# Packed norm of the differential output, and its products ahead of the latent branch's

## The chip, the cores and the metric

One Trainium2 chip, one of its cores. A core has a matrix engine (PE, TensorE), three elementwise engines (DVE = VectorE, ACT = ScalarE, POOL = GpSimd) and queues that move data between memory and the on-chip buffer; SP (SyncE) issues most of those transfers. Each engine runs its own list of instructions in order and waits on semaphores for the others. The metric is the device time of one execution in microseconds (us), as the median of several runs.

## What is computed

Two transformer blocks over 256 tokens of width 1024, all in float32. The second block has two layers; each layer begins with a mixer of two attention branches, and only this mixer matters here:

```python
def _diff_attention(q, k, v, ...):          # 8 heads, head width 128
    ...
    o = jnp.concatenate(outs, axis=1)
    o = _rmsnorm(o, subln_g) * (1.0 - lam_init)      # per token and head, over 128 values
    return o.reshape(B, S, H * DIFF_V_DIM)

def _mixer(h, ...):
    ...
    o_a = _diff_attention(...)               # differential branch, width 1024
    o_b = _mla(...)                          # latent branch, width 512
    g = jax.nn.sigmoid(gl + b_gate)
    g_a, g_b = g[..., :D_MODEL], g[..., D_MODEL:]
    m = g_a * (o_a @ w_branch_diff) + g_b * (o_b @ w_branch_mla)
    return m @ w_out
```

`_rmsnorm` multiplies by 1/sqrt(mean of squares + 1e-5) and a gain. After the mixer come a layer norm and, in layer 0, a dense feed-forward; in layer 1, a mixture of 8 experts.

## The kernel before

Activations of the mixer are held with channels on the 128 partitions and 256 tokens along the free axis, 8 channel tiles for width 1024. The differential branch's output is `OA` (8 tiles, one per head, since a head is 128 wide), the latent branch's is `OB` (4 tiles). `QD` and `KDF` are 8-tile buffers that are free again by the time of interest. PSUM has 8 banks of 128 x 512 values; `next_bank()` hands them out in rotation, `fill` makes PE wait until a bank's previous content was read (`free`), `full` makes the reader wait for the products, and `drained` waits until a bank was read. Weights come as slabs of at most 2 MB through a ring of 4 slots; SP issues each load in the order of the list `stream` (line 245) as soon as the load four places earlier was released.

Each engine's order in the mixer is written out by hand, once for both layers `l` (0 and 1): `pe_mixer2` (line 2100), `act_mixer2` (2291), `dve_mixer2` (2387). What matters is the second half, from the gate product `g2(0)` on:

- PE (lines 2243 to 2279): `g2(0)`; `diff_turn(3)`, `mla_scores(0)`, `diff_out(3)`; `g2(1)`; `mla_turn(0)`, `mla_scores(1)`, `mla_out(0)`; `g2(2)`; the four products "dn" of a 128 x 128 matrix of ones with the squares in `QD` (2255), which give the sum of squares of each head and token in all 128 rows alike, one bank for two heads; `mla_turn(1)`; `g2(3)` in two pieces around `mla_out(1)`; the latent branch's products "bm" (weights `bmla`, lines 2262 to 2265, 32 matmuls); a wait for `oa_stages` 4 l + 4 (2266); the differential branch's products "bd" (weights `bdiff`, two slabs, 64 matmuls, 2267 to 2272); a transpose of the side input; the output product (line 1676, `pe_out`). `g2(n)` is a quarter of the gate projection, done as seven products of half-size blocks (`pe_gate_seven`, line 1798 is its matmul); POOL prepares sums of the weights for it (`pool_gate_sums`, lines 1766 to 1772).
- ACT (2365 to 2378): the sigmoids of gate quarter 0 (`g2(0)`, line 2315), then `diff_out(3)` (two copies out of PSUM, 2320 and 2322), the exponentials of the latent branch's first four heads (2287), the squares of `OA` into `QD` (2370), sigmoids 1, `mla_out(0)` (copies of the transposed weights, 2327, then of the output, 2329), exponentials of the second four heads, sigmoids 2, `mla_out(1)`, the square root of the whole `QD` (128 x 2048, line 2377), sigmoids 3. The exponential, the sigmoid and the square root need different function tables; a switch shows as ACT_TABLE_LOAD.
- DVE (2500 to 2525): combines the seven gate products (`gate(n, bank)`, lines 1817 to 1829), the latent branch's softmax around that (`mla_weights`, 2461: scores, maxima, then two pieces of `gate` while ACT takes the exponentials, then the reciprocal and the scaling 2479), the mean of squares from the "dn" banks into `QD` (2510, four times 128 x 512), then, once ACT has taken the root, the reciprocal of the whole `QD` (2517), `OA` times it (2519), gain (2520), and at last `dve_merge` (1682): gate times "bm", then gate times "bd", and their sum, bank by bank.

Two helpers already used in the first block appear in the change: `head_sums` (line 720) multiplies by a 128 x 32 stationary matrix, four times into the four 32-row bands of one bank; `head_spread` (line 727) multiplies one 32-row band by the 32 x 128 matrix `pick`, which copies a row of the band to all 128 output rows.

Of the kernel before, what the change touches and what calls it, by code (L numbers as in the profile page):

```python
# [36 lines left out]
ALU = mybir.AluOpType  # L37
# [140 lines left out]
def two_blocks(nc, dram, out):  # L178

    with ExitStack() as ctx:  # L180
# [5 lines left out]
        def named(name):  # L186
            if name not in sem:
                sem[name] = ctx.enter_context(nc.semaphore(name))
            return sem[name]
# [53 lines left out]
        stream.append(("ffn", "ffn2", U_DENSE))  # L243
        for l in range(DEPTH_2):
            for name, n in (("lat_", 0), ("latr_", 0), ("dqk_", 0), ("dv_", 0), ("dqk_", 1), ("dv_", 1), ("dqk_", 2), ("uq_", 0),
                            ("dqk_", 3), ("ukv_", 0), ("g2_", 0), ("g2_", 1), ("g2_", 2), ("g2_", 3), ("bmla_", 0),
                            ("bdiff_", 0), ("bdiff_", 1), ("out2_", 0), ("out2_", 1)):
                stream.append(((f"{name}{l}", n), dram[f"{name}{l}"][n], dram[f"{name}{l}"].shape[2]))
                if name == "g2_":
                    stream.append(((f"g2sum_{l}", n), None, 0))  # L250
            if l == 0:
                slabs("pleproj_0")
                slabs("plegate_0")
                stream.append(("ffn", "dense", U_DENSE))
            else:
                slabs("pleproj_1")
                stream.append((("plegate_1", 0), dram["plegate_1"][0], dram["plegate_1"].shape[2]))
                stream.append(("experts", "experts", N_EXPERTS * U_EXPERT))
# [15 lines left out]
        def fill(pe, key, bank):  # L274

            if turns[bank]:
                pe.wait_ge(psum_free[bank], turns[bank])
            turns[bank] += 1
            job[key] = bank, turns[bank], fillings[bank] + 1
            return PS[bank]  # L280

        def filled(ins, key):
            ins.then_inc(psum_full[job[key][0]], 1)
            fillings[job[key][0]] += 1
# [14 lines left out]
        def slab(pe, key):  # L299
            load = first_load[key]  # L300
            pe.wait_ge(slot_loaded[load % SLOTS], 16 * (load // SLOTS + 1))
            return slot[load % SLOTS]

        def released(key, by):
            last_reader[first_load[key]] = psum_full[job[by][0]], job[by][2]
# [425 lines left out]
        def next_bank():  # L731
            rotation[0] = (rotation[0] + 1) % 8
            return rotation[0]
# [1003 lines left out]
        X_SUM = xflat.rearrange("p (q k s) -> p q k s", q=4, k=4)  # L1737
        G_PART = ff[:, 2:4, :].rearrange("p n (u g s) -> p (n u) g s", u=2, g=2)

        def gate_sums(l, n):  # L1740

            load = first_load[f"g2sum_{l}", n]
            return load, [slot[load % SLOTS][:, 1024 * i:1024 * (i + 1)].rearrange("p (k g c) -> p k g c", k=4, g=2)
                          for i in range(4)]
# [347 lines left out]

        def pool_extras(pool, l):

            pool.wait_ge(named("oa_stages"), 4 * l + 1)
            pool.dma_start(PLE_TM, dram["ple"][l]).then_inc(named("ple_loaded"), 16)
            if l == 1:
                pool.dma_start(ROUTER, dram["router"]).then_inc(named("router_loaded"), 16)

        def pe_mixer2(pe, l):  # L2100
# [148 lines left out]
            mla_scores(1)  # L2249
            mla_out(0)  # L2250
            g2(2)
            pe.wait_ge(named("oa_stages"), 4 * l + 1)
            for b in range(4):
                ps = fill(pe, ("dn", l, b), next_bank())
                filled(pe.matmul(ps[:, :], ones, QD[:, 2 * b:2 * b + 2, :], start=True, stop=True), ("dn", l, b))
            mla_turn(1)
            pe_gate_seven(pe, l, 3, SEVEN[0:4])
            mla_out(1)
            pe_gate_seven(pe, l, 3, SEVEN[4:7])
            for g in range(2):  # L2260
                drained(pe, ("mo", l, g))
            w = slab(pe, (f"bmla_{l}", 0))
            for b in range(0, 8, 2):
                product_cm(pe, ("bm", l, b), next_bank(), w, 1024, [(b * P, P), ((b + 1) * P, P)], OB, 4)
            released((f"bmla_{l}", 0), ("bm", l, 6))
            pe.wait_ge(named("oa_stages"), 4 * l + 4)
            for s in range(2):
                w = slab(pe, (f"bdiff_{l}", s))
                for j in range(2):
                    product_cm(pe, ("bd", l, 4 * s + 2 * j), next_bank(), w, 512,  # L2270
                               [(2 * j * P, P), ((2 * j + 1) * P, P)], OA, KD)
                released((f"bdiff_{l}", s), ("bd", l, 4 * s + 2))
            pe.wait_ge(named("ple_loaded"), 16 * (l + 1))
            ps = fill(pe, ("pleT", l), next_bank())
            for k in range(2):
# [15 lines left out]
        def act_mixer2(act, ch, l):  # L2291
# [29 lines left out]
                ps = full(act, ("do", l, a))  # L2321
                free(act.copy(OA[:, 2 * a:2 * a + 2, :], ps[:, :].rearrange("p (k s) -> p k s", s=S)), ("do", l, a))

            def mla_out(g):
                for b in (0, 2):
                    ps = full(act, ("mt", l, g, b))
                    free(act.copy(PT2.rearrange("p h b s -> p (h b s)")[:, b * 512:(b + 1) * 512], ps[:, :]), ("mt", l, g, b))
                ps = full(act, ("mo", l, g))
                free(act.copy(OB[:, 2 * g:2 * g + 2, :], ps[:, :].rearrange("p (k s) -> p k s", s=S)), ("mo", l, g))

# [31 lines left out]
            for t in range(T):  # L2362
                ps = full(act, ("uv", l, t))
                free(act.copy(VM[:, t, :], ps[:, :]), ("uv", l, t))
            g2(0)
            diff_out(3)
            act_softmax(act, l, "mla", 0, 12 * l + 8)
            for a in range(4):
                drained(act, ("do", l, a))
            act.activation(QD, OA, ACT.Square).then_inc(named("oa_stages"), 1)  # L2370
            g2(1)
            mla_out(0)
            act_softmax(act, l, "mla", 1, 12 * l + 10)
            g2(2)
            mla_out(1)
            act.wait_ge(named("oa_stages"), 4 * l + 2)
            act.activation(QD, QD, ACT.Sqrt).then_inc(named("oa_stages"), 1)
            g2(3)

        def dve_row_max(dve, ch, t, g):  # L2380

# [5 lines left out]
        def dve_mixer2(dve, ch, l):  # L2387
# [112 lines left out]
            diff_weights(3)  # L2500
            gate(0, 0, 1, 2, 3)
            diff_turned(3)
            mla_weights(0, lambda: gate(1, 0, 1))
            gate(1, 2, 3)
            mla_turned(0)
            mla_weights(1, lambda: gate(2, 0, 1))
            gate(2, 2, 3)
            for b in range(4):
                ps = full(dve, ("dn", l, b))
                free(v.tensor_scalar(QD[:, 2 * b:2 * b + 2, :], ps[:, :].rearrange("p (k s) -> p k s", s=S), 1.0 / P, EPS,  # L2510
                                     ALU.mult, ALU.add), ("dn", l, b))
                drained(dve, ("dn", l, b))
            dve.sem_inc(named("oa_stages"), 1)
            mla_turned(1)
            gate(3, 0, 1)
            dve.wait_ge(named("oa_stages"), 4 * l + 3)
            ch.step(v.reciprocal(QD, QD))  # L2517
            init = 0.8 - 0.6 * math.exp(-0.3 * l)
            ch.step(v.tensor_tensor(OA, OA, QD, ALU.mult))
            v.tensor_scalar(OA, OA, col(f"subln{l}"), 1.0 - init, ALU.mult, ALU.mult).then_inc(named("oa_stages"), 1)  # L2520
            gate(3, 2, 3)
            dve.wait_ge(named("gates_ready"), 4 * (l + 1))
            dve_merge(dve, ch, ("bm", l), ("bd", l), gates2, KDF, QD, (8, 0))
            ps = full(dve, ("pleT", l))
            free(v.tensor_copy(PLE_CM, ps[:, :].rearrange("p (k s) -> p k s", s=S)), ("pleT", l))

# [883 lines left out]
```

## Time and profile before

| | us |
|---|---|
| median of 3 runs | 2604.66 (2604.38 to 2609.56) |
| the profiled execution | 2605.08 |
| its span (first to last instruction) | 2603.1 |
| outside the span | 1.98 |
| PE busy in the span | 2518.7 (97%) |
| DVE / ACT / POOL busy | 1002.7 / 365.6 / 130.6 |
| second half of layer 0's mixer, from the end of `g2(0)` to the output product | 1051 to 1152 |
| the same of layer 1 | 1576 to 1678 |
| chain that ended last, by engine | PE 90%, DVE 4%, DMA 3%, ACT 2% |

The span is the time from the first to the last instruction of one traced execution. "Busy" is the time in which an engine had an instruction running. The chain that ended last is followed back from the last instruction: at each step to what released it. Most of the chain is PE, so a time off another engine counts only where PE waits for it.

### The profile page before, as it was taken

How to read it: one execution, taken by the hardware profiler on the slowest of the kernel's cores; microseconds unless marked ns; L12 is line 12 of the kernel's file. 1: busy time of each engine (PE TensorE's matmuls, PEld its weight loads, DVE VectorE, ACT ScalarE, POOL GpSimd, SP SyncE). 2: the span in 40 equal slices, each digit the busy share in tenths (PEclk: the TensorE clock that was granted, in tenths of full speed). 3: DMA queues.
4: the chain of work that ended last, by engine and by line, in shares of the span. 5: the costliest groups of instructions: out<-in, count | busy, mean ns of one | idle time of the engine just before them, and what ended most of it. 6: DMA issues, size and time to landing. Idle time of an engine off the chain costs nothing.

```text
span 2603.1 us, 74060 instructions
## 1 busy us (share of the span) xinstructions
PE 2518.7 (97%) x33806; PEld 2146.4 (82%) x33806; DVE 1002.7 (39%) x1856; ACT 365.6 (14%) x842; POOL 130.6 (5%) x114
## 2 busy tenths in 40 slices
PE   8999999999999999999999999999999999999998
PEld 8966778887698577876994778769999998999997
DVE  5663464633477734444666235440000001000002
ACT  1001241210100023401000234120000001000000
POOL 0000000000100001400000014010000000000000
PEclk9999999999999999999999999999999999999999
DMA  6445242013444542345435323579999999999996
GB/s 260 148 144 196 105 146 110 4 59 130 146 170 150 194 166 82 130 166 209 164 114 197 140 104 129 232 259 368 426 427 426 426 426 401 426 427 426 426 425 256
DMA packets 58054, 607.72 MB, mean 233 GB/s; under 512 B 7365, under 2 KB 7493, under 8 KB 12353
## 3 DMA queue, kind: packets, MB, share of 16 engines
q1 hardware_dynamic: 52272, 587.74, 56.7%
q0 software_dynamic: 5648, 18.04, 2.1%
q8 instruction: 104, 1.70, 0.3%
q14 instruction: 30, 0.24, 0.0%
HBM read 599.66 MB, written 6.09 MB: 233 GB/s over the span
## 4 chain that ended last, share of the span: by engine, by line
PE 90%; DVE 4%; DMA 3%; ACT 2%; issue 1%; SPq 0%; DVEq 0%; ACTq 0%
PE bank L2804 19%; PE bank L314 16%; PE bank L470 16%; PE bank L2817 10%; PE bank L497 7%; PE bank L324 5%; PE bank L1676 3%; PE bank L1798 3%; DMA slot<-in_experts 3%; PE bank L1244 2%; PE bank L1662 1%; DVE arena L2517 1%; PE bank L972 1%; PE bank L2736 1%; PE bank L1267 1%
## 5 line engine op out<-in xcount | busy, mean ns | idle before, releaser
L2804 PE MATMUL bank<-arena,slot 128*64 128x84 f32 x14336 | 540.9, 236 | 12.9 <-issue 7.3
L2804 PEld LDWEIGHTS bank<-arena,slot 128*64 128x64 f32 x14336 | 527.4, 137 | 19.2 <-issue 17.2
L314 PE MATMUL bank<-h_cm,slot 128*128 128x256 f32 x1472 | 324.1, 381 | 0.4 <-ACT h_cm L361 0.2
L314 PEld LDWEIGHTS bank<-h_cm,slot 128*128 128x128 f32 x1472 | 280.1, 191 | 44.4 <-issue 6.5
L3003 DVE TENSOR_TENSOR ff<-ff,bank 128x168 f32<-128x168 f32 x112 | 36.9, 330 | 638.8 <-PE bank L2804 634.6
L2817 PE MATMUL bank<-ff,arena 128*64 128x84 f32 x5376 | 212.8, 238 | 7.6 <-issue 7.2
L2817 PEld LDWEIGHTS bank<-ff,arena 128*64 128x64 f32 x5376 | 202.0, 138 | 13.4 <-issue 13.4
L470 PE MATMUL bank<-arena 128*128 128x128 f32 x1584 | 187.8, 275 | 1.1 <-DVE arena L560 1.1
L470 PEld LDWEIGHTS bank<-arena 128*128 128x128 f32 x1584 | 182.2, 192 | 1.3 <-DVE arena L560 1.3
L314 PE MATMUL bank<-arena,slot 128*128 128x256 f32 x608 | 133.3, 380 | 2.3 <-DVE arena L2520 2.3
L470 PEld LDWEIGHTS bank<-h_cm,slot 128*128 128x128 f32 x1056 | 123.1, 195 | 10.2 <-issue 10.2
L314 PEld LDWEIGHTS bank<-arena,slot 128*128 128x128 f32 x608 | 114.7, 190 | 19.9 <-DVE arena L2520 3.2
L470 PE MATMUL bank<-h_cm,slot 128*128 128x128 f32 x1056 | 127.0, 279 | 3.9 <-DVE h_cm L373 3.2
L2940 ACT ACTIVATE ff<-bank 128x168 f32<-128x168 f32 x112 | 34.8, 311 | 667.9 <-PE bank L2804 667.9
L324 PE MATMUL bank<-slot,h_cm 128*128 128x512 f32 (+1 forms) x288 | 120.9, 577 | 0.7 <-ACT h_cm L357 0.6
L324 PEld LDWEIGHTS bank<-slot,h_cm 128*128 128x128 f32 x288 | 54.6, 192 | 61.7 <-issue 60.9
L497 PE MATMUL bank<-arena,ff 128*128 128x512 f32 x180 | 86.5, 592 | 0.0
L1676 PE MATMUL bank<-slot,arena 128*128 128x512 f32 x192 | 82.9, 592 | 0.0
L541 ACT ACTIVATE ff<-arena 128x512 f32<-128x512 f32 x33 | 20.8, 631 | 402.3 <-DVE arena L587 402.3
L1676 PEld LDWEIGHTS bank<-slot,arena 128*128 128x128 f32 x192 | 36.3, 190 | 44.5 <-issue 44.0
L2817 PE MATMUL bank<-ff,x_tm 128*64 128x84 f32 x1792 | 69.9, 236 | 0.6 <-issue 0.6
L497 PEld LDWEIGHTS bank<-arena,ff 128*128 128x128 f32 x180 | 34.2, 190 | 43.0 <-issue 37.5
(474 smaller groups left out, 2899.6 us busy)
## 6 DMA issues: line engine op xcount, KB each, us to landing
slot<-in_experts SPq DMA_DIRECT2D x112, 2048.0 KB, 16.1
arena<-in_experts SPq DMA_DIRECT2D x84, 1024.0 KB, 11.8
slot<-in_ffn SPq DMA_DIRECT2D x22, 2048.0 KB, 8.3
x_tm<-in_experts SPq DMA_DIRECT2D x28, 1024.0 KB, 11.6
slot<-in_ffn SPq DMA_DIRECT2D x22, 1024.0 KB, 4.9
slot<-in_dense SPq DMA_DIRECT2D x11, 2048.0 KB, 7.8
slot<-in_dqk SPq DMA_DIRECT2D x8, 2048.0 KB, 7.7
slot<-in_g SPq DMA_DIRECT2D x8, 2048.0 KB, 7.7
```

What stands on the lines that cost most here:

```text
L314: ins = pe.matmul(ps[0:m, j * S:(j + 1) * S], w[:, k * width + c0:k * width + c0 + m], rhs[:, k, :], start=k == 0, stop=k == ks - 1)
L324: ins = pe.matmul(ps[:, 0:n], lhs[:, k, t * P:(t + 1) * P], w[:, k * width + c0:k * width + c0 + n], start=start and k == 0, stop=stop and ...
L470: ins = pe.matmul(ps[:, g, :], left[q][:, k, g, :], right[q][:, k, :], start=k == 0, stop=k == 3)
L497: ins = pe.matmul(PS[DOWN_BANK[q]][:, :], left[q], right[q], start=first, stop=u == U_DENSE - 1, skip_group_check=True)
L972: ins = pe.matmul(ps[:, j * S:(j + 1) * S], w[:, c0:c0 + P], h_cm[:, k, :], start=k == 0, stop=k == KD - 1)
L1244: ins = pe.matmul(ps[rows, h * width + c0:h * width + c0 + 64], left(rows, a, p, i), right(rows, a, p, i), start=True, stop=True)
L1676: ins = pe.matmul(ps[:, :], src[:, k, t * P:(t + 1) * P], w[:, k * 512:(k + 1) * 512], start=k == 0, stop=k == KD - 1)
L1798: ins = pe.matmul(out[:, g, :], left[q][:, k, g, :], right[q][:, k, :], start=k == 0, stop=k == 3)
L2804: ins = pe.matmul(bank[64 * c:64 * c + 64, m * PLACES:(m + 1) * PLACES], weights[:, c0:c0 + 64], CURRENT[:, k, :], start=k == 0, stop=k == ...
L2817: ins = pe.matmul(PS[4 + d // 4][64 * c:64 * c + 64, (d % 4) * PLACES:(d % 4 + 1) * PLACES], weights[:, c0:c0 + 64], ff[:, 2 + par, kk * P ...
L2940: act.activation(ff[:, par, 0:2 * PLACES], PS[par][:, 0:2 * PLACES], ACT.Silu).then_inc(silu_ready, 1)
L3003: v.tensor_tensor(ff[:, 2 + par, 0:2 * PLACES], ff[:, par, 0:2 * PLACES], PS[2 + par][:, 0:2 * PLACES], ALU.mult).then_inc(hidden_ready, 1)
```

## The change

In the second half of the mixer, for both layers:

- The norm of `OA` is packed. "dn" becomes four products with a 128 x 32 matrix of ones into the four 32-row bands of one bank, so DVE's mean of squares, ACT's root and DVE's reciprocal each handle 128 x 512 values (`OA_INVERSE`) where they handled 128 x 2048. The factor 1 - lam_init is folded into the mean of squares. Four `head_spread` products ("dnb") then bring the inverse to all 128 rows, into four banks, and DVE multiplies each bank with the gain and `OA` in one instruction.
- On PE the differential branch's products come ahead of the latent branch's; `mla_out(1)` moves from the middle of `g2(3)` to between the two slabs of "bd". The slab order of the stream follows (`bdiff` 0, `bdiff` 1, `bmla`), and in `dve_merge` the roles are swapped.
- On ACT the sigmoids of quarters 0, 1 and 3 and the copies of the transposed weights (`mla_turned`) change places with the softmax and output steps; on DVE only one gate bank, not two, is combined ahead of the scaling in `mla_weights`.
- In layer 1 the load of `LATE_GATE` (2 MB), which SP issues ahead of the first `bdiff` slab, thereby moves ahead of `bmla`.

```diff
@@ -243,8 +243,8 @@
         stream.append(("ffn", "ffn2", U_DENSE))
         for l in range(DEPTH_2):
             for name, n in (("lat_", 0), ("latr_", 0), ("dqk_", 0), ("dv_", 0), ("dqk_", 1), ("dv_", 1), ("dqk_", 2), ("uq_", 0),
-                            ("dqk_", 3), ("ukv_", 0), ("g2_", 0), ("g2_", 1), ("g2_", 2), ("g2_", 3), ("bmla_", 0),
-                            ("bdiff_", 0), ("bdiff_", 1), ("out2_", 0), ("out2_", 1)):
+                            ("dqk_", 3), ("ukv_", 0), ("g2_", 0), ("g2_", 1), ("g2_", 2), ("g2_", 3), ("bdiff_", 0),
+                            ("bdiff_", 1), ("bmla_", 0), ("out2_", 0), ("out2_", 1)):
                 stream.append(((f"{name}{l}", n), dram[f"{name}{l}"][n], dram[f"{name}{l}"].shape[2]))
                 if name == "g2_":
                     stream.append(((f"g2sum_{l}", n), None, 0))
@@ -1737,6 +1737,8 @@
         X_SUM = xflat.rearrange("p (q k s) -> p q k s", q=4, k=4)
         G_PART = ff[:, 2:4, :].rearrange("p n (u g s) -> p (n u) g s", u=2, g=2)
 
+        OA_INVERSE = QD[:, 0:2, :].rearrange("p k s -> p (k s)")
+
         def gate_sums(l, n):
 
             load = first_load[f"g2sum_{l}", n]
@@ -2092,7 +2094,7 @@
 
         def pool_extras(pool, l):
 
-            pool.wait_ge(named("oa_stages"), 4 * l + 1)
+            pool.wait_ge(named("oa_stages"), 5 * l + 1)
             pool.dma_start(PLE_TM, dram["ple"][l]).then_inc(named("ple_loaded"), 16)
             if l == 1:
                 pool.dma_start(ROUTER, dram["router"]).then_inc(named("router_loaded"), 16)
@@ -2249,27 +2251,32 @@
             mla_scores(1)
             mla_out(0)
             g2(2)
-            pe.wait_ge(named("oa_stages"), 4 * l + 1)
+            pe.wait_ge(named("oa_stages"), 5 * l + 1)
+            ps = fill(pe, ("dn", l), next_bank())
             for b in range(4):
-                ps = fill(pe, ("dn", l, b), next_bank())
-                filled(pe.matmul(ps[:, :], ones, QD[:, 2 * b:2 * b + 2, :], start=True, stop=True), ("dn", l, b))
+                ins = pe.matmul(ps[32 * b:32 * b + 32, :], ones[:, 0:32], QD[:, 2 * b:2 * b + 2, :], start=True, stop=True)
+            filled(ins, ("dn", l))
             mla_turn(1)
             pe_gate_seven(pe, l, 3, SEVEN[0:4])
-            mla_out(1)
             pe_gate_seven(pe, l, 3, SEVEN[4:7])
+            pe.wait_ge(named("oa_stages"), 5 * l + 4)
+            for b in range(4):
+                head_spread(pe, ("dnb", l, b), b, OA_INVERSE)
+            pe.wait_ge(named("oa_stages"), 5 * l + 5)
+            for s in range(2):
+                w = slab(pe, (f"bdiff_{l}", s))
+                for j in range(2):
+                    product_cm(pe, ("bd", l, 4 * s + 2 * j), next_bank(), w, 512,
+                               [(2 * j * P, P), ((2 * j + 1) * P, P)], OA, KD)
+                released((f"bdiff_{l}", s), ("bd", l, 4 * s + 2))
+                if s == 0:
+                    mla_out(1)
             for g in range(2):
                 drained(pe, ("mo", l, g))
             w = slab(pe, (f"bmla_{l}", 0))
             for b in range(0, 8, 2):
                 product_cm(pe, ("bm", l, b), next_bank(), w, 1024, [(b * P, P), ((b + 1) * P, P)], OB, 4)
             released((f"bmla_{l}", 0), ("bm", l, 6))
-            pe.wait_ge(named("oa_stages"), 4 * l + 4)
-            for s in range(2):
-                w = slab(pe, (f"bdiff_{l}", s))
-                for j in range(2):
-                    product_cm(pe, ("bd", l, 4 * s + 2 * j), next_bank(), w, 512,
-                               [(2 * j * P, P), ((2 * j + 1) * P, P)], OA, KD)
-                released((f"bdiff_{l}", s), ("bd", l, 4 * s + 2))
             pe.wait_ge(named("ple_loaded"), 16 * (l + 1))
             ps = fill(pe, ("pleT", l), next_bank())
             for k in range(2):
@@ -2321,10 +2328,12 @@
                 ps = full(act, ("do", l, a))
                 free(act.copy(OA[:, 2 * a:2 * a + 2, :], ps[:, :].rearrange("p (k s) -> p k s", s=S)), ("do", l, a))
 
-            def mla_out(g):
+            def mla_turned(g):
                 for b in (0, 2):
                     ps = full(act, ("mt", l, g, b))
                     free(act.copy(PT2.rearrange("p h b s -> p (h b s)")[:, b * 512:(b + 1) * 512], ps[:, :]), ("mt", l, g, b))
+
+            def mla_out(g):
                 ps = full(act, ("mo", l, g))
                 free(act.copy(OB[:, 2 * g:2 * g + 2, :], ps[:, :].rearrange("p (k s) -> p k s", s=S)), ("mo", l, g))
 
@@ -2362,20 +2371,22 @@
             for t in range(T):
                 ps = full(act, ("uv", l, t))
                 free(act.copy(VM[:, t, :], ps[:, :]), ("uv", l, t))
-            g2(0)
             diff_out(3)
             act_softmax(act, l, "mla", 0, 12 * l + 8)
             for a in range(4):
                 drained(act, ("do", l, a))
             act.activation(QD, OA, ACT.Square).then_inc(named("oa_stages"), 1)
-            g2(1)
+            g2(0)
+            mla_turned(0)
             mla_out(0)
             act_softmax(act, l, "mla", 1, 12 * l + 10)
+            g2(1)
+            act.wait_ge(named("oa_stages"), 5 * l + 2)
+            act.activation(OA_INVERSE, OA_INVERSE, ACT.Sqrt).then_inc(named("oa_stages"), 1)
             g2(2)
+            mla_turned(1)
+            g2(3)
             mla_out(1)
-            act.wait_ge(named("oa_stages"), 4 * l + 2)
-            act.activation(QD, QD, ACT.Sqrt).then_inc(named("oa_stages"), 1)
-            g2(3)
 
         def dve_row_max(dve, ch, t, g):
 
@@ -2500,27 +2511,31 @@
             diff_weights(3)
             gate(0, 0, 1, 2, 3)
             diff_turned(3)
-            mla_weights(0, lambda: gate(1, 0, 1))
-            gate(1, 2, 3)
+            mla_weights(0, lambda: gate(1, 0))
+            gate(1, 1, 2, 3)
             mla_turned(0)
-            mla_weights(1, lambda: gate(2, 0, 1))
-            gate(2, 2, 3)
-            for b in range(4):
-                ps = full(dve, ("dn", l, b))
-                free(v.tensor_scalar(QD[:, 2 * b:2 * b + 2, :], ps[:, :].rearrange("p (k s) -> p k s", s=S), 1.0 / P, EPS,
-                                     ALU.mult, ALU.add), ("dn", l, b))
-                drained(dve, ("dn", l, b))
+            mla_weights(1, lambda: gate(2, 0))
+            gate(2, 1, 2, 3)
+            ps, kept = full(dve, ("dn", l)), (0.2 + 0.6 * math.exp(-0.3 * l)) ** 2
+            ins = v.tensor_scalar(OA_INVERSE, ps[:, :], 1.0 / (P * kept), EPS / kept, ALU.mult, ALU.add)
+            free(ins, ("dn", l))
+            drained(dve, ("dn", l))
             dve.sem_inc(named("oa_stages"), 1)
             mla_turned(1)
-            gate(3, 0, 1)
-            dve.wait_ge(named("oa_stages"), 4 * l + 3)
-            ch.step(v.reciprocal(QD, QD))
-            init = 0.8 - 0.6 * math.exp(-0.3 * l)
-            ch.step(v.tensor_tensor(OA, OA, QD, ALU.mult))
-            v.tensor_scalar(OA, OA, col(f"subln{l}"), 1.0 - init, ALU.mult, ALU.mult).then_inc(named("oa_stages"), 1)
-            gate(3, 2, 3)
+            dve.wait_ge(named("oa_stages"), 5 * l + 3)
+            v.reciprocal(OA_INVERSE, OA_INVERSE).then_inc(named("oa_stages"), 1)
+            gate(3, 0, 1, 2, 3)
+            for b in range(4):
+                ps = full(dve, ("dnb", l, b))
+                part = OA[:, 2 * b:2 * b + 2, :]
+                ins = v.scalar_tensor_tensor(part, ps[:, :].rearrange("p (k s) -> p k s", s=S), col(f"subln{l}"), part,
+                                             ALU.mult, ALU.mult)
+                free(ins, ("dnb", l, b))
+            for b in range(4):
+                drained(dve, ("dnb", l, b))
+            dve.sem_inc(named("oa_stages"), 1)
             dve.wait_ge(named("gates_ready"), 4 * (l + 1))
-            dve_merge(dve, ch, ("bm", l), ("bd", l), gates2, KDF, QD, (8, 0))
+            dve_merge(dve, ch, ("bd", l), ("bm", l), gates2, KDF, QD)
             ps = full(dve, ("pleT", l))
             free(v.tensor_copy(PLE_CM, ps[:, :].rearrange("p (k s) -> p k s", s=S)), ("pleT", l))
 
```

## Rows read from the trace of the kernel before

**Rows 1.** Windows: us, busy time per engine (instructions), granted PE clock, DMA share, GB/s
```profile
1050.00:1152.00 102.00, 97.50 (x651) 87.87 (x650) 54.19 (x69) 32.58 (x67) 20.76 (x11) 1.00 0.44 168
```

**Rows 2.** Waits of PE, whole span: total us, times, longest us
```profile
PE bank L2200 <- ACT arena L2327: 3.7, 2, 1.8
...
PE bank L314 <- DVE arena L2520: 2.3, 2, 1.2
...
PE bank L2188 <- DVEq L2481: 1.7, 2, 1.0
PE bank L2162 <- ACT arena L2320: 1.6, 2, 0.8
```

**Rows 3.** Chain that ended last, layer 0: start us, us, what
```profile
1052.79 1.71 ACT arena L2315 x4
...
1064.80 4.89 DVE arena L2479 x2
```

**Rows 4.** Timeline of PE, layer 0: start us, us, operation [idle before, releaser]
```profile
1089.83 3.60 PE L2255 MATMUL bank<-arena,consts 128*128 128x512 f32 x8
1093.27 1.47 PE L2188 MATMUL bank<-consts,arena 128*128 128x128 f32 x12
...
1108.73 13.98 PE L314 MATMUL bank<-arena,slot 128*128 128x256 f32 x64
1123.89 27.89 PE L314 MATMUL bank<-arena,slot 128*128 128x256 f32 x128 [1.18 <-DVE arena L2520]
```

**Rows 5.** Timeline of all engines in the first block, where the packed forms run
```profile
601.53 1.06 PE L720 MATMUL bank<-arena,consts 128*32 128x512 f32 x8 [1.45 <-ACT arena L1505]
...
604.05 3.35 DVE L1621 RECIPROCAL ff<-ff 128x512 f32<-128x512 f32 x1 [0.69 <-ACT ff L1508]
613.09 1.14 PE L727 MATMUL bank<-ff,consts 32*128 32x512 f32 x8
...
614.35 0.87 DVE L1628 SCALAR_TENSOR_TENSOR arena<-arena,cols,bank 128x256 f32<-128x256 f32 x2 [6.95 <-PE bank L727]
```

**Rows 6.** Timeline of DVE, first block and layer 0
```profile
313.20 2.44 DVE L1118 SCALAR_TENSOR_TENSOR arena<-arena,cols,bank 128x256 f32<-128x256 f32 x6
...
1085.70 2.40 DVE L2479 TENSOR_TENSOR arena<-arena,ff 128x512 f32<-128x512 f32 x2
...
1128.48 2.48 DVE L1686 TENSOR_TENSOR arena<-bank,arena 128x512 f32<-128x512 f32 x4 [3.13 <-ACT arena L2315]
```

**Rows 7.** The four loads of `bdiff` slabs, from issue to landing
```profile
DMA to landing us min/median/max: 8.2/10.1/17.5
```

**Rows 8.** Timeline of PE: its longer stalls in other stages
```profile
223.11 1.36 PE L403 MATMUL bank<-consts,xn 128*128 128x128 f32 x8 [2.26 <-DVE xn L391]
...
683.25 1.09 PE L403 MATMUL bank<-consts,xn 128*128 128x128 f32 x8 [1.85 <-DVE xn L391]
685.93 6.42 PE L470 MATMUL bank<-h_cm,slot 128*128 128x128 f32 x32 [1.59 <-DVE h_cm L373]
...
1425.32 1.97 PE L403 MATMUL bank<-consts,x_tm 128*128 128x128 f32 x8 [2.83 <-DVE x_tm L2062]
...
1759.40 4.19 PE L2817 MATMUL bank<-ff,arena 128*64 128x84 f32 x64 [2.04 <-issue]
...
2522.89 4.86 PE L2804 MATMUL bank<-arena,slot 128*64 128x84 f32 x128 [2.73 <-DMA slot<-in_experts]
```

**Rows 9.** Windows at those stalls, columns as in rows 1
```profile
222.00:228.00 6.00, 4.74 (x18) 3.81 (x19) 2.67 (x8) 1.64 (x5) 0.00 (x0) 0.72 1.02 433
684.00:692.00 8.00, 6.41 (x35) 6.20 (x33) 7.78 (x12) 2.64 (x5) 7.31 (x15) 0.57 0.56 214
1424.00:1430.00 6.00, 4.68 (x18) 3.91 (x19) 4.44 (x7) 2.13 (x5) 0.00 (x0) 0.72 1.03 431
1758.00:1764.00 6.00, 4.60 (x81) 4.60 (x83) 0.00 (x0) 0.00 (x0) 0.00 (x0) 0.72 0.12 46
2520.00:2528.00 8.00, 5.28 (x146) 5.12 (x142) 0.12 (x1) 0.31 (x1) 0.00 (x0) 1.00 1.01 427
```

## The prediction

> **What bounds the kernel now.** I read the page's chain that ended last first: nine tenths of it is PE, so a change counts by what it takes from or adds to PE's list. Then the windows: in the half of the mixer that the change touches, PE is busy 97.5 of 102 us at the full clock, 2.4 GHz, and DMA is in use under half of the time [rows 1]. So this stage is bound by PE, with about 4.5 us of waits to be had. The list of PE's waits names them: four places, each once per layer, 9.3 us in all (3.7 + 2.3 + 1.7 + 1.6) [rows 2]. The chain says what stands behind them. `diff_out(3)` waits for a copy that ACT makes only after the four sigmoids of quarter 0 (1.71 us, and a table switch), and `mla_turn(0)` waits for the scaling of the softmax, 4.89 us, which DVE starts after two gate banks [rows 3]. `mla_out(0)` waits for copies behind the next sigmoids, and "bd" for root, reciprocal, product and gain over 128 x 2048 values.
>
> **The sum, part by part.** It is made in the profiled execution, 2605.08 us (span 2603.1 and 1.98 around it), and carried over to the median of the runs, 2604.66, as a difference; the two stand 0.42 apart.
>
> *Waits removed.* In the new ACT order no sigmoid stands ahead of the copies for `diff_out(3)` and `mla_out(0)`; in the new DVE order only one gate bank stands ahead of the scaling, and ACT's exponentials start without a table switch. I take all three waits as gone. The wait of "bd" is replaced, below. A wait shown as idle is a little short, since matmul records overlap: "dn" ends at 1093.43 by its record, while the next one starts at 1093.27 [rows 4]. With 0.16 for each of eight, 9.3 + 1.3 = 10.6 us. What is next late at `mla_turn(0)`: the scaling starts when the exponentials are done, by my estimate 4 us earlier than before (no table switch on ACT, one gate bank less on DVE), and PE comes under 1 us earlier, so it stays hidden even at 4.89.
>
> *"dn" packed.* Before, 3.44 us from its start to the next product [rows 4]. Four products of the same form, 128 x 32 stationary and 512 columns, run in the first block in 1.06 us [rows 5]. Two layers: 2 x 2.38 = 4.8 us less. The Trainium skill ("TensorEngine Tiling (Array Packing)", section Theoretical Speedup) gives up to 4 times for four column tiles, an estimate of 0.86 us and 0.4 us more gain in all; the row says 3.2 times, and the row is used.
>
> *The new wait.* Per layer PE now does four spreads and then needs the scaled `OA`. The spreads of the same form take 1.14 us, and DVE's first instruction on them starts 1.26 us after their start [rows 5]. Then four reads of a bank with gain and `OA`, 128 x 512 each. No row shows this form at this size. From below, four reads of a bank with two operands: 2.48 us. From above, twice four of the three-operand form at 128 x 256, 2.44 / 6 each: 3.25 us [rows 6]. I take 2.7, nearer to the first, since its size is the same and a longer instruction pays its start once. With 0.1 us for the hand-over, an estimate, "bd" starts 4.06 us after the spreads do; bounds 3.8 to 4.6. Nothing covers it: `mla_out(1)` stands after the first slab. Two layers: 8.1 us (7.7 to 9.2), of which PE idles about 2.9 each.
>
> *Hidden at no cost.* (a) Mean, root and reciprocal of 128 x 512. In the first block the reciprocal ends 5.87 us after the packed product starts (604.05 + 3.35 - 601.53) [rows 5]; here up to 2 us of queueing on DVE come on top. PE covers it with `mla_turn(1)` and all of `g2(3)`: 15.46 us before, `mla_out(1)` included [rows 4]. If that cover were gone, each us late would cost one per layer. (b) Added waits. In DVE's queue the gate banks of quarter 3 stand behind the wait for the root, and PE needs those banks again only eight fills later. In ACT's queue the sigmoids of quarter 2 and the copies of the transposed weights stand behind the wait for DVE's mean; the copies free banks that the second and fourth spread fill, a whole `g2(3)` later. (c) `mla_weights(1)` runs earlier and now beside POOL's weight sums; its scaling may go from 2.40 to 4.89 us [rows 3, 6], against some 2.5 us of slack before `mla_turn(1)`, an estimate. (d) Loads: the `bdiff` slabs are issued at the end of `g2(2)`, and the slowest of four landed after 17.5 us [rows 7]; the first is needed some 19 us later, the second 33. `bmla` has all of "bd", 27.89 us [rows 4]. (e) `LATE_GATE` is queued right behind the last gate slab of layer 1. If the two shared the queue, that slab would land up to 9.3 us later (17.5 - 8.2), and POOL's sums with it; POOL is some 6 us ahead of PE there by my estimate, so the bound is about 3 us of PE's time. I take zero, since of loads issued together the first landed in 8.2. (f) "bm" as the last product: each of its banks takes 3.5 us (13.98 / 4) [rows 4], and DVE merges it with two instructions of some 0.6 each (2.48 / 4) [rows 6]. (g) POOL's and ACT's later steps keep their order relative to PE. The experts' loads, which keep DMA full [rows 9], are issued on releases behind this stage, so they move along.
>
> Sum without the clock: 10.6 + 4.8 - 8.1 = 7.3 us less, 2597.4.
>
> *The clock.* The new idle of about 2.9 us per layer is longer than any wait in this stage before (1.8 at most, and the clock stayed at 1.00 [rows 1, 2]). What longer stalls do is in rows 8 and 9: after 2.26, 2.83 and 2.04 us the granted clock fell to the lower level, 1.2 GHz, mean 0.72 over the 6 us around it, which is 0.28 x 6 = 1.7 us of lost work; after 1.85 and 1.59 us close together it was 0.57 over 8 us, 3.4 us lost; after 2.73 us at 2522 it held [rows 8, 9]. Stalls that long fell three times in four, so I forecast a fall after each new wait: 2 x 1.7 = 3.4 us back, all of it on "bd". [...]
>
> **Forecast: 7.3 - 3.4 = 3.9 us less, 2600.8 us.**
>
> **Rivals.** (1) *The clock holds* at both waits, as it did at 2522: 2597.4. (2) *It falls at one* of the two: 2599.1. For both: one hold in four rows, and DVE may finish sooner than I say. Against: the new idle is at least as long as those that fell. (3) *Slower than before: the clock stays low longer.* Place: the first slab of "bd", behind the spreads and the idle. Price: half of the low time per layer. It turns slower once the low time after each wait passes 7.3 us, since 7.3 us of gain is then used up; at 10 us each it gives 2597.4 + 10 = 2607.4. For it: the 684 us stall shows 6.9 us low (0.43 x 8 x 2) [rows 9]. Against: there a second stall followed; here 27.8 us of dense products do. At 6.9 us it is 2604.3, no change. (4) *The change doesn't do what it says:* the packed forms run one after the other. Then "dn" gains nothing and the spreads take as long as "dn" did: 4.8 us and about 0.7 lost, 2606.3 with two falls. Against it stand the measured 1.06 and 1.14 [rows 5]. (5) *The new wait hits its upper bound:* 1.1 us more, 2601.9 with two falls.
>
> **How the numbers follow.** Two falls, the forecast: 0.50 ((5) is 0.1 of it). One fall: 0.25. None: 0.16. Clock low for long: 0.06, of which 0.03 slower. Packed forms serial or another wait of that size: 0.03. The range that leaves 0.2 out reaches from below the no-fall case with the lower bound of the new wait, 2597.0, to the forecast with the upper bound and half a us of scatter, 2602.5; I widen the lower end to 2596.5 for waits that I may have priced short. A measurement of this kernel tells about 0.2%, 5.2 us, from no change: faster means under 2599.45. No fall is faster, one fall a little more often than not, two falls one time in five: 0.16 + 0.15 + 0.10 = 0.41. Slower 0.04; the rest 0.55.
>
> **What would show it.** After: no wait at L2162, L2188 and L2200's first use; "dn" 1.1 us; spreads 1.1, then about 2.9 us of idle on PE before the first "bd", released by DVE's last scaling; four DVE instructions of 0.6 to 0.8 us; the reciprocal at 3.35; the windows behind the new idle at 0.72 over 6 us or at 1.00. Wrong if a slab load or the root ends later than PE arrives, or if the clock behaves otherwise.

## The result and the profile after

After: 2630.39 us (median of 4 runs, 2628.70 to 2633.45). Before, beside it: 2604.52. The ratio is 1.0098, interval 1.0083 to 1.0113: slower by some 25.9 us. The forecast was 2600.8, with 2602.5 as the upper end of its range, so it was wrong, and on the other side. The profiled execution took 2628.70 us, its span 2626.6, that is 23.5 more than the span before.

**The mixer did what the forecast said, up to the clock.** PE's timeline of layer 0 after the change (start us, us, operation, idle before and its releaser) answers [rows 4]:

```profile
1085.47 1.06 PE L2257 MATMUL bank<-arena,consts 128*32 128x512 f32 x8
1086.47 1.53 PE L2190 MATMUL bank<-consts,arena 128*128 128x128 f32 x12
...
1100.43 1.14 PE L727 MATMUL bank<-arena,consts 32*128 32x512 f32 x8
1104.56 17.14 PE L314 MATMUL bank<-arena,slot 128*128 128x256 f32 x64 [2.98 <-DVEq L2536]
```

"dn" takes 1.06 us, and the next product starts 1.00 after it where it was 3.44. The first slab of "bd" starts 4.13 us after the spreads, behind 2.98 us of idle. DVE's four scalings, on its timeline, start 1.16 us after the spreads and take 2.73:

```profile
1101.59 2.73 DVE L2531 SCALAR_TENSOR_TENSOR arena<-bank,cols,arena 128x512 f32<-128x512 f32 x4 [0.63 <-PE bank L727]
```

PE's waits over the whole span (total us, times, longest) answer [rows 2]:

```profile
PE bank L2819 <- issue: 29.3, 30, 8.6
...
PE bank L2832 <- issue: 7.5, 6, 1.9
PE bank L314 <- DVEq L2536: 6.0, 2, 3.0
...
PE bank L470 <- DVE arena L2644: 1.4, 1, 1.4
```

The three waits of the mixer that were to go are gone. But one slab of 64 matmuls, which took 13.98 us before [rows 4], takes 17.14 in layer 0 and 15.77 in layer 1. The windows there (from and to, us, busy time of PE, of PE's weight loads, of DVE, ACT and POOL, granted clock, DMA share, GB/s) show why, first layer 0, then layer 1:

```profile
1102.00:1104.00 2.00, 0.00 (x0) 0.00 (x0) 2.00 (x4) 0.79 (x2) 0.47 (x1) 0.99 0.73 311
1104.00:1106.00 2.00, 1.44 (x4) 1.17 (x4) 0.32 (x1) 0.00 (x0) 0.00 (x0) 0.50 0.95 403
1106.00:1108.00 2.00, 2.00 (x6) 1.64 (x5) 0.00 (x0) 0.00 (x0) 0.00 (x0) 0.50 0.97 360
1108.00:1110.00 2.00, 2.00 (x6) 1.55 (x6) 0.00 (x0) 0.00 (x0) 0.00 (x0) 0.50 1.13 463
1110.00:1112.00 2.00, 2.00 (x9) 1.69 (x8) 0.00 (x0) 0.00 (x0) 0.00 (x0) 0.80 0.99 416
...
1632.00:1634.00 2.00, 2.00 (x8) 1.63 (x7) 0.00 (x0) 0.00 (x0) 0.00 (x0) 0.76 0.98 418
1634.00:1636.00 2.00, 2.00 (x6) 1.62 (x5) 0.00 (x0) 0.00 (x0) 0.00 (x0) 0.50 0.96 391
1636.00:1638.00 2.00, 2.00 (x9) 1.73 (x9) 0.00 (x0) 0.00 (x0) 0.00 (x0) 0.89 1.12 461
```

A window wholly at the lower level, 1.2 GHz, shows 0.50. The shortfalls in layer 0, 0.01 + 3 x 0.50 + 0.20 = 1.71, are then 1.71 / 0.50 x 2 us = 6.8 us at the lower level; in layer 1 it is 3.4 us. The slabs lost 3.16 and 1.79 us by it.

**Where 23.5 us went.** By the starts of the same operation in both traces, "half" being the stretch from the first product of `mla_scores(0)` to the output product:

| stretch | before | after | difference |
|---|---|---|---|
| up to the half of layer 0 | 1051.43 | 1050.86 | -0.57 |
| half of layer 0 | 100.62 | 100.38 | -0.24 |
| from there to the half of layer 1 | 424.55 | 426.76 | +2.21 |
| half of layer 1 | 100.95 | 99.02 | -1.93 |
| the rest, up to the span's end | 925.55 | 949.58 | +24.03 |

The two halves give 2.17 us, and the stretch between them takes 2.21 back, in two places. At 1217 us the first product of layer 0's feed-forward (L470) waits for DVE's last read of a bank, 1.4 us in the list above, where the kernel before waits 0.7:

```profile
PE bank L470 <- issue: 0.7, 1, 0.7
```

The wait is 1.41 to 1.46 us in all seven kernels with the change and 0.73 in all seven without it; the change takes five banks per layer for the norm where it took four, so a product gets another bank of the rotation, which is the likely reason and was not tried by itself. The rest, 1.5 us, lies behind the stall of 2.83 us at the layer norm [rows 8], which is the same in both: the clock stays low for 3.4 us before and for 6.8 after, and from the end of the stall to the next but one group of products (L2115 before, L2117 after) PE takes 20.1 us before and 21.6 after.

So the loss lies behind the mixer, in the experts' stage, where the diff changes nothing. There PE's waits that no other engine releases ("issue") are 36.8 us (29.3 + 7.5) where the kernel before has 15.1:

```profile
PE bank L2817 <- issue: 7.8, 25, 2.0
PE bank L2804 <- issue: 7.3, 25, 1.3
PE bank L2804 <- DMA slot<-in_experts: 4.3, 3, 2.7
```

That is 21.7 more. 3.8 less of waiting for loads (4.3 to 0.5) and 4.7 more of busy time (830.23 us in the window from 1745 to the end against 825.58, at a mean clock of 0.98 against 0.99) bring it to 22.6 of the 24.0. The waits are not spread evenly. PE's timeline after has two of over 8 us, at places where the kernel before has none over 1.4:

```profile
1958.20 7.81 PE L2819 MATMUL bank<-arena,slot 128*64 128x84 f32 x127 [8.61 <-issue]
...
2394.50 4.01 PE L2819 MATMUL bank<-arena,slot 128*64 128x84 f32 x62 [8.47 <-issue]
```

Between them one more cluster stands near 2184 us. These are the three times that the outer of the stage's two loops (pairs of experts, four passes; the inner loop has seven) goes back to its beginning. And one queue moves more there: from 1745 us to the end, the queue that brings instructions has 7 packets before and 34 after.

```profile
q8 instruction: 7, 0.11, 0.0%
```

```profile
q8 instruction: 34, 0.56, 0.2%
```

(The first fence is the kernel before, the second the one after; packets, MB, share of the DMA engines.) The 27 packets more stand in three groups of nine, at 1953 to 1995, 2171 to 2215 and 2389 to 2432 us, at those three returns; the kernel before has none between 1781 and 2583 us. So the theory that the runs had to test, **A: PE fetches the code of its experts' loop anew.** In PE's compiled list the loop begins 34 instructions further in (24,896 in place of 24,862), since the change makes PE's mixer code longer; nothing else about the loop is new. Its rival, **B: the transfers.** The change moves the load `LATE_GATE` ahead of others and shifts the mixer's loads, and the experts' transfers meet something else.

### The profile page after: what moved, and what is told of

Same layout as the page of the kernel before. It is cut to its first block, busy times and chain, and to the rows that moved or that the text cites. A ratio compares the mean times of both kernels' runs of the same rounds, so it can differ in the third digit from the quotient of the medians.

```text
span 2626.6 us, 74086 instructions
## 1 busy us (share of the span) xinstructions
PE 2527.2 (96%) x33822; PEld 2153.4 (82%) x33822; DVE 984.3 (37%) x1854; ACT 358.3 (14%) x838; POOL 134.5 (5%) x114
## 3 DMA queue, kind: packets, MB, share of 16 engines
q8 instruction: 131, 2.15, 0.3%
## 4 chain that ended last, share of the span: by engine, by line
PE 93%; issue 2%; DVE 2%; DMA 2%; ACT 1%; DVEq 0%; SPq 0%; ACTq 0%
PE bank L2819 19%; PE bank L314 18%; PE bank L470 16%; PE bank L2832 10%; PE bank L497 7%; PE bank L324 5%; PE bank L1800 4%; PE bank L1676 3%; PE bank L1244 2%; DMA slot<-in_experts 2%; PE bank L1662 1%; PE bank L972 1%; PE bank L2751 1%; PE bank L1267 1%; PE bank L2143 0%
## 5 line engine op out<-in xcount | busy, mean ns | idle before, releaser
L2819 PE MATMUL bank<-arena,slot 128*64 128x84 f32 x14336 | 548.0, 237 | 31.4 <-issue 29.3
L2819 PEld LDWEIGHTS bank<-arena,slot 128*64 128x64 f32 x14336 | 533.3, 138 | 38.8 <-issue 38.1
L470 PE MATMUL bank<-arena 128*128 128x128 f32 x1584 | 187.7, 275 | 0.0
L470 PEld LDWEIGHTS bank<-arena 128*128 128x128 f32 x1584 | 182.2, 192 | 0.0
L470 PEld LDWEIGHTS bank<-h_cm,slot 128*128 128x128 f32 x1056 | 125.1, 198 | 10.6 <-issue 8.4
L470 PE MATMUL bank<-h_cm,slot 128*128 128x128 f32 x1056 | 129.0, 282 | 4.2 <-DVE h_cm L373 2.8
L2832 PEld LDWEIGHTS bank<-ff,x_tm 128*64 128x64 f32 x1792 | 67.4, 137 | 2.8 <-issue 2.8
```

What stands on the lines that cost most here:

```text
L470: ins = pe.matmul(ps[:, g, :], left[q][:, k, g, :], right[q][:, k, :], start=k == 0, stop=k == 3)
L2819: ins = pe.matmul(bank[64 * c:64 * c + 64, m * PLACES:(m + 1) * PLACES], weights[:, c0:c0 + 64], CURRENT[:, k, :], start=k == 0, stop=k == ...
L2832: ins = pe.matmul(PS[4 + d // 4][64 * c:64 * c + 64, (d % 4) * PLACES:(d % 4 + 1) * PLACES], weights[:, c0:c0 + 64], ff[:, 2 + par, kk * P ...
```

## The experiments

Most kernels below carry a block of instructions ahead of the experts' loop, in a branch that is never entered (the experts run in one pass here), so that PE's code is so many instructions longer and PE does nothing more:

```diff
+                with pe.If(p > MAX_PASSES - 2):
+                    for _ in range(64):
+                        pe.wait_ge(named("consts_loaded"), 16)
                 with pe.Fori(0, N_EXPERTS // 2) as pair:
```

Two such waits make one instruction, and the branch itself adds 2: this one adds 34.

**The kernel before, with 34 and with 128 instructions; the kernel after, with 222 (256 in all); the kernel after, with its `LATE_GATE` load behind `bdiff`.** The last one's edit:

```diff
-                if key == ("bdiff_1", 0):
+                if key == ("bmla_1", 0):
```

> The kernel before, with nothing changed in the mixer: ahead of the experts' loop PE's code gets a block that is never entered (a branch on the pass number, its body only waits that are already met), 34 instructions long, so that the loop begins at the same place in PE's code as in the changed kernel. Theory A (the loss is made in the experts' stage, by PE waiting for its own instructions, and hangs on where the loop lies): slower than before by about 24 us, 2628, with some 27 more packets on the instruction queue and waits of PE named issue of some 29 us at the experts' first product, as after. Theory B (the loss comes from the change's transfers: slab order and the earlier load of the late gate): 2604.5, no change. Theory C (the loss comes from the mixer's new order, for instance a clock that stays low): 2604.5.

> The same with a block of 128 instructions that is never entered. Theory A in its strict form (only the place of the loop matters, counted in fetch pieces of the code): the place is now 94 instructions further than in the changed kernel, and 2604.5 where the bad places are a narrow stretch; 2628 where every later place is bad. Theories B and C: 2604.5.

> The changed kernel with a block of 222 instructions that is never entered ahead of the experts' loop: the loop begins 256 instructions behind its place in the kernel before. Theory A: the experts' stage goes back to its time before, and what is left is the mixer's own difference, 2 us less than before by the two traces (0.2 in layer 0, 1.9 in layer 1), 2602.5. Theories B and C: 2630, as after.

> The changed kernel, with the load of the late gate issued behind the two differential slabs, about where it was before; PE's code is the same to the instruction. Theory B: most of the loss is gone, 2605 to 2610. Theories A and C: 2630, as after.

| kernel | us | ratio to before (interval) | PE's issue waits in the stage | q8 packets there |
|---|---|---|---|---|
| before | 2605.07 | 1 | 15.1 | 7 |
| before, +34 | 2627.03 | 1.0088 (1.0071 to 1.0104) | 32.5 | 35 |
| before, +128 | 2875.95 | 1.1026 (1.1004 to 1.1048) | 224.5 | 143 |
| after, +222 | 2605.16 | 0.9998 (0.9988 to 1.0007) | 15.5 | 8 |
| after, load moved | 2629.42 | 1.0092 (1.0075 to 1.0109) | 35.8 | 35 |

Thirty-four instructions that are never executed cost the kernel before 22.0 us, and 222 of them give the kernel after 25 us back. The load's place does nothing. Theory A stands, B falls, and with it C of the expectations (the mixer's new order), which before + 34 doesn't have. After + 222 was expected at 2602.5; the 2.2 us between the halves, above, are what that left out. The waits of before + 34 have the same place and size as those of after:

```profile
1957.42 7.85 PE L2804 MATMUL bank<-arena,slot 128*64 128x84 f32 x127 [8.54 <-issue]
...
2394.41 5.93 PE L2804 MATMUL bank<-arena,slot 128*64 128x84 f32 x76 [8.52 <-issue]
```

At 128 the size was missed by far: I expected 2604.5 or 2628, and it took 2876. Its waits show what else there is:

```profile
PE bank L2804 <- issue: 200.5, 73, 7.8
PE bank L2817 <- issue: 24.0, 16, 2.0
```

They stand all along the stage, 6.8 us at 1815, 7.2 at 1895, 7.9 at 1973 and so on, with smaller ones between. A pass of the inner loop takes some 40 us here (28 in 1129 us), so this is code fetched anew by the inner loop, where before + 34 has its long waits only at passes of the outer one. With PE that slow the loads move 309 GB/s between 1745 and 2874 us, against 405 between 1745 and 2603 before.

The Trainium skill ("Runtime: NRT & Kernel Launch", section Instruction fetch mechanics) has the frame for this: PE keeps 128 KiB of code, 2048 instructions, refilled in blocks of 16 KiB, 256 instructions, and a taken branch to code that isn't there makes PE wait for its fetch. The trace agrees on the block: 2.15 MB / 131 packets of that queue after = 16.4 KB each, and before, 104 packets for the 26,771 instructions of PE's compiled list, one for some 257. The same section of the Trainium skill also speaks of two blocks as all that is kept; for PE the trace speaks against that, since the kernel before runs 28 passes of an inner loop of some 1602 instructions, over six blocks, with 7 packets.

**Does the cost grow with the shift, or set in by steps?** The kernel before, with 16, 64, 192 and 226 instructions.

> The kernel before with 16 instructions that PE jumps over ahead of the experts' loop, in a block that is never entered; nothing else is changed. So far 0 more gave 2605 us, 34 gave 2627, 128 gave 2876 and (with the change) 222 gave 2605. Theory S (steps: the loop's code is refetched only once its end passes some point within a block of 256 instructions, and 16 is still short of it): 2605 us, the experts' waits on issue near 15 us, some 8 instruction packets in that stage. Theory G (the cost grows evenly with the shift, 22 us by 34): 2605 + 16/34 x 22 = 2615 us. A time above 2620 speaks against both.

> The kernel before with 64 skipped instructions ahead of the experts' loop. Theory S (steps): one of the two levels seen so far, near 2627 us (a refetch at the outer loop's passes alone) or near 2876 (at each pass of the inner loop). Theory G (even growth between the two known points, 22 us at 34 and 271 at 128, so 2.65 us for each further instruction): 2605 + 22 + 30 x 2.65 = 2706 us.

> The kernel before with 192 skipped instructions ahead of the experts' loop. The loop's code then reaches into one block of 256 instructions more than at 0, 34 or 128 (by its start at 222 within a block and its 1602 instructions: 8 blocks in place of 7). Theory S, if what decides is how far the end reaches into its last block: the end lies 32 instructions into that block, less than at 0 (96), and the time is 2605 us. Theory N, if the number of blocks decides: no better than at 128, 2876 us or more. Theory G (even growth): 2876 + 64 x 2.65 = 3046 us.

> The kernel before with 226 skipped instructions ahead of the experts' loop, which then begins just at a block of 256. Every theory under which only the place within the block counts (S, N): 2605 us or a little less; the 15 us that the stage still waits on issue in the kernel before stay, if they are not refetches (some 8 instruction packets in the stage), and go in part if they are. Were it the distance itself: over 3000 us.

With the 1602 instructions of the inner loop, its end follows from its start. All seven places, counted in the compiled list and in blocks of 256 from its beginning:

| added | inner loop starts at (in its block of 256) | ends at (in which block) | us | issue waits |
|---|---|---|---|---|
| 226 | 0 | 66 (7th) | 2613.15 | 14.8 |
| 0 | 30 | 96 (7th) | 2605.04 | 15.1 |
| 16 | 46 | 112 (7th) | 2604.61 | 9.5 |
| 34 | 64 | 130 (7th) | 2627.03 | 32.5 |
| 64 | 94 | 160 (7th) | 2632.45 | 38.6 |
| 128 | 158 | 224 (7th) | 2875.95 | 224.5 |
| 192 | 222 | 32 (8th) | 2611.87 | 16.7 |

Steps, not growth: 16 costs nothing (even growth: 2615), 64 costs little more than 34 (2706), and 192 is nearly free (3046). The branch itself costs nothing either (it is in 16 too). Counted like this, the number of blocks, theory N, doesn't decide. At 192 and 226 I expected 2605 and missed 7 and 8 us. Each has one long wait of its own in the stage's first pass, as the timeline of before + 192 shows:

```profile
1752.97 8.72 PE L2804 MATMUL bank<-arena,slot 128*64 128x84 f32 x173 [5.86 <-issue]
```

(5.14 us at 1752 in before + 226.) Why is open.

What is shown is that the place of the loop in PE's code decides, and, by the one kernel moved a whole block (after + 222, which stands where before stands), that it repeats with 256 instructions. Which rule decides is only argued. The outer loop ends 72 instructions behind the inner one in the compiled list, so with 0, 16, 34 and 64 added it ends at 168, 184, 202 and 232 of the 7th block. One rule then fits all seven rows and both sizes of the loss: a loop whose end lies past some point of its last block, between 184 and 202, is fetched anew at each pass. At 34 and 64 that is the outer loop alone (the inner one ends at 130 and 160), at 128 the inner one (224), elsewhere neither. One reading is that PE fetches ahead past the loop's end and drops the loop's beginning for it; it leaves open why the eight blocks at 192 stay. Another is theory N: if the chip's blocks began 55 to 72 instructions earlier than the list's, that point would be a block's edge, the slow loops would be those of 8 blocks, and all seven rows would fit as well. No run here tells the two apart.

**What the change itself is worth, and what the new wait costs.** With the loop at its old place, after is 0.9998 of before (0.9988 to 1.0007, that is from 3.1 us less to 1.8 more): no gain that these runs can tell from none is left of the 7.3 us that the sum had without the clock. The four kernels below all have the loop there. *Idle filled*: three products whose result isn't used, after the spreads, keep PE at work; a small copy on DVE frees their bank.

```diff
             for b in range(4):
                 head_spread(pe, ("dnb", l, b), b, OA_INVERSE)
+            ps = fill(pe, ("idle", l), next_bank())
+            for b in range(3):
+                ins = pe.matmul(ps[:, :], ones, QD[:, 2 * b + 2:2 * b + 4, :], start=True, stop=True)
+            filled(ins, ("idle", l))
             pe.wait_ge(named("oa_stages"), 5 * l + 5)
```

*Covered*: `mla_out(1)`, which stood between the slabs of "bd", goes between the spreads and the wait. *By bank*: the wait for all of `OA` goes; the first product of "bd" waits for two heads at a time. *Both* has the two.

```diff
+            mla_out(1)
             pe.wait_ge(named("oa_stages"), 5 * l + 5)
...
-                if s == 0:
-                    mla_out(1)
```

```diff
-                head_spread(pe, ("dnb", l, b), b, OA_INVERSE)
-            pe.wait_ge(named("oa_stages"), 5 * l + 5)
+                head_spread(pe, (("dnb", l), b), b, OA_INVERSE)
...
-                               [(2 * j * P, P), ((2 * j + 1) * P, P)], OA, KD)
+                               [(2 * j * P, P), ((2 * j + 1) * P, P)], OA, KD, turned=("dnb", l) if s == j == 0 else None)
```

> The changed kernel with the experts' loop at its old place in the fetch pieces (as after_pad222, which took 2605.2), and three products whose result nobody needs put into PE's wait between the spreads and the first differential product of each layer, 2.6 us of the 2.98. Nothing is shortened by it. Theory A (the first slab of products runs slow, 17.1 and 15.8 us where 13.9 is its time, because the clock falls in that wait): the clock stays at 1.00 there, 3.2 + 1.8 = 5.0 us less, 2600.2. Theory B (the slab is slow for another cause, such as its weights or the bank's readers): no change, 2605.2.

> The changed kernel, loop at its old place, with the second latent output (1.45 us of products) between the spreads and the wait, where the change has it between the slabs. Theory A (the wait's length and the clock's fall are the two prices): the wait shrinks from 2.98 to 1.5 us, 2.9 us less in both layers, and a stall of 1.5 is one that did not lower the clock before: 5.0 more, 2597.3. Theory B (the clock falls anyway): 2602.3.

> The changed kernel, loop at its old place; the first differential product waits for each pair of heads as it comes to them and no longer for all four at once. Theory A: it starts two us sooner (three of DVE's four multiplications, 0.68 each, lie beside it), 4.0 us less in both layers, the wait is about 1 us and the clock holds: 5.0 more, 2596.2. Theory B (the clock falls anyway): 2601.2.

> The last two together. Theory A: no wait is left between spreads and products, 2 x 2.98 = 6.0 us less, and the clock holds, 5.0 more: 2594.2, faster than both kernels. Theory B (the clock falls anyway): 2599.2.

| kernel, loop at its old place | us | ratio to before (interval) | idle ahead of "bd", layer 0 | half of layer 0 |
|---|---|---|---|---|
| before (2604.84 in this set) | | 1 | 1.18 | 100.62 |
| after, +222 | 2605.16 | 0.9998 (0.9988 to 1.0007) | 2.98 | 100.36 |
| idle filled | 2600.59 | 0.9984 (0.9975 to 0.9992) | 0.21 | 97.33 |
| covered | 2597.75 | 0.9973 (0.9962 to 0.9984) | 1.53 | 95.68 |
| by bank | 2597.71 | 0.9974 (0.9964 to 0.9984) | 0.92 | 95.24 |
| both | 2594.59 | 0.9961 (0.9948 to 0.9974) | none | 94.08 |

Idle filled is the cleanest of them. PE's timeline, layer 0:

```profile
1100.86 1.14 PE L727 MATMUL bank<-arena,consts 32*128 32x512 f32 x8
1101.93 2.84 PE L2267 MATMUL bank<-arena,consts 128*128 128x512 f32 x6
1104.98 14.08 PE L314 MATMUL bank<-arena,slot 128*128 128x256 f32 x64 [0.21 <-DVEq L2540]
```

"bd" starts 4.12 us after the spreads, as late as in after (4.13), but its slab takes 14.08 us where it took 17.14. So the slab's loss came from the idle ahead of it, by way of the clock, not from what "bd" itself waits for. In all four kernels the granted clock is 1.00 in every window around "bd", and the times came within 1.5 us of what was expected. *Both* beats the kernel before by 10.3 us and the kernel after by 35.8.

## Why the prediction was wrong, point by point

- *Waits removed*: right. All three are gone, and nothing late stands in their place in the mixer.
- *"dn" packed*: right. 1.06 us, 1.00 to the next product.
- *The new wait*: right. 4.13 us (forecast 4.06), idle 2.98 (2.9), scalings 2.73 (2.7), spreads 1.14.
- *Sum without the clock*: 7.3 us forecast. The halves are 0.24 + 1.93 shorter although the slabs lost 3.16 + 1.79: 7.1.
- *Hidden at no cost, (a) to (f)*: none of these came to the path, by the list of waits. (e) was tried by itself: the load's place changes nothing. Not among them is the wait that did come, 0.7 us more at L470 in layer 0's feed-forward.
- *Hidden at no cost, (g)*: **the step that failed.** "The experts' loads ... move along" took a stage that the diff doesn't touch to be unchanged. Its data are, but its code is not where it was. The sum had no term for the length of PE's program ahead of a loop, and no rival had one: 24.0 us, more than three times all that the change could gain. The rows that could have raised the question were there: in the kernel before PE waits 15.1 us on "issue" in this loop, and I read the 2.04 among them [rows 8] as a datum on the clock only.
- *The clock*: the mechanism was right, the size was not. Two falls at 1.7 us each were forecast; the slabs lost 3.16 and 1.79. A third loss was not in the sum, the longer low clock behind the layer norm's stall, 1.5 us. Together 6.5 us (3.16 + 1.79 + 1.5) against 3.4, and with the 0.7 us at L470, 7.1 - 6.5 - 0.7 leaves nothing. That is what after + 222 shows: no difference.
- *Rivals*: (3) came nearest in kind, a clock that stays low longer, but low times of 6.8 and 3.4 us stay under the 7.3 each from which it decides. None of the rivals is what made the kernel slower.
- *What would show it*: the windows told the clock's part at once, and the wait on "issue" in the experts' stage stood outside everything that I had listed.

## What to carry to other kernels

Where a loop's body is a good part of what the engine holds of its code, an edit ahead of it is also a shift of the loop: compare the "issue" waits and the packets of the instruction queue in that stage between the two profiles first, and move the loop (here 16 instructions, or a whole 256, did no harm; 192 and 226 cost 7 and 8 us) before the edit is judged. A wait that is bought with a shorter list is paid twice where it lets the clock fall; put work that is there anyway into it, or let the first product wait for its first operands only (here 7.4 us each against after + 222, and 10.6 both).

## What was not expected of the hardware

- Instructions that are never executed changed the time of the same loop between 2604.6 and 2876 us, by where they put it.
- After one and the same stall the low clock came in two sizes. After the stall of 2.83 us at the layer norm it lasted 3.4 us in the kernel before, in all its padded versions and in covered, by bank and both, and 6.8 us in after, after + 222, after with the load moved and idle filled. After the new wait of 2.98 us it lasted 6.8 us in layer 0 and 3.4 in layer 1. What chooses between them is open; no run was made for it.
- Waits of 1.53 us (covered) and of 0.92 (by bank) ahead of the same product left the clock at 1.00.
